# Moments per head, eight banks for the second gate, the joined operand made first and the last sigmoid behind the split, in a three-block transformer kernel

## The chip, the core and the metric

The kernel runs on one core of one Trainium2 chip. The metric is the device time of one execution in microseconds. The core has TensorE (PE, matrix products), VectorE (DVE), ScalarE (ACT), GpSimd (POOL) and SyncE (SP, which here issues the loads of the weight stream). Each engine runs its own instructions in program order and waits on semaphores for the others.

## What is computed

Three model blocks run one after the other on 256 tokens of width 1024. The change touches the second only. It has three branches on the same normalized input `h`, a gate for each, and a product that merges them (`s` = 256 tokens; `h @ w_in` is done piece by piece):

```python
h = rmsnorm(x, norm_pre) * (1.0 + scale) + shift
(aq, ak, av, ao, az, ai, af, ba, bb, bz,
 cq, ckc, cvc, cks, cvs, ckw, cvw, cg, cz, mg) = split_cols(h @ w_in + b_in)
hf = mlstm_chunkwise(...)                                  # 4 heads of 256
mu = jnp.mean(hf, axis=-1, keepdims=True)
hf = (hf - mu) * lax.rsqrt(jnp.mean(jnp.square(hf - mu), axis=-1, keepdims=True) + 1e-5)
y_a = jax.nn.sigmoid(ao) * (hf.reshape(b, s, W_A) * mlstm_norm) * jax.nn.silu(az)
u = causal_dwconv(ba * jax.nn.sigmoid(bb), conf_dw_w, conf_dw_b)     # 31 taps
y_b = jax.nn.silu(layernorm(u, conf_ln_g, conf_ln_b)) * jax.nn.silu(bz)
y_c = nsa(cq, ..., cg, ...) * jax.nn.silu(cz)              # cg: gates of the sparse attention
g = jax.nn.sigmoid(mg)                                     # three gates of 1024
merged = g[0] * (y_a @ w_branch[0]) + g[1] * (y_b @ w_branch[1]) + g[2] * (y_c @ w_branch[2])
x = x + gate * rmsnorm(merged @ w_out, norm_post)
```

## The kernel before

**Weights.** All large weights come as one stream of tiles (128 x 1024 fp32, 512 KB) into a ring of 8 slots, loaded by SP. To keep fp32 accuracy a tile is cut in two: ACT rounds it into one of four `ring_high` buffers (L480, `round_tile`, which waits until the tile four places back has been used by PE), and DVE subtracts that from the tile in place, giving `ring_low` (L486, `split_tile`, which waits for the rounding). A product is then three matmuls, high by low, low by high, high by high (L554 to L556). `round_through(A, g)` and `split_through(V, g)` do this for all tiles up to `g` that have not been done; where they are called in ACT's and DVE's programs sets when. Some tiles are used whole, by fp32 matmuls without a split (the compression weights, the narrow gate product).

**Products.** `Proj` makes n products of 24 matmuls, one per weight tile, into PSUM banks taken in turn from `banks`. Product j waits for its split tile and, from the second use of a bank, until the result in it has been read (`out.at(j - nb)`). `on_act` and `on_dve` round or split two tiles ahead (`AHEAD = 2`) of the product that they read. `hand_over` in the constructors records who frees each bank for the next user.

**Second block, in PE's order.** The conformer's first products; the mLSTM (`Mlstm`): scores, transposed weights and values of four heads, then five tiles of compression weights (`comp.pe_first(T, 0, 5)`, L2449), then the transposes of the normalized head rows (`t_y`, L1046, which wait for all eight rows of `normed`; from the fifth column on each also waits for DVE to have read the bank, L2811), then the gates `g_ao` and `g_az`; `Merge` 0 (gate product `p_mg`, branch product `p_w`); the conformer's end (`Conformer`: `p_bz`, sums, layer norm); `Merge` 1; the sparse attention (`Nsa`); `Merge` 2, whose gate products stand in `Nsa`; then the output product.

- In `Mlstm.dve` four `weigh` and four `out` steps take turns with taps of the conformer's convolution (`conv.dve(V, 3)`). Behind them come two splits (`g_ao.proj.g + 1`), then for eight half rows `bn_stats` (L2796) and `bn_aggr` (L2798), `rs` (L2800, with a square root on ACT, L2710), the normalization (L2806), two more splits (`g_ao.proj.g + 3`), and the column scaling (L2811). `values(h)` on PE waits for `out(h - 2)`, whose bank it writes.
- In `Conformer.act` and `Conformer.dve` the layer norm is a chain: mean, centering, squares, `rs`, square root, scaling (L2950), silu (L2931), times `silu_bz` (L2953). Tiles up to `next_tile + 3`, that is tiles 0 to 3 of the second gate, are rounded and split inside the chain, ahead of `rs`.
- In `Merge` ACT first rounds the branch `y` into `split_high` (L1068) with DVE's half (L1073) behind it, then reads the gate's products through a sigmoid (`func_of`, L2363); DVE multiplies the branch product with the gate (L2881) and adds it to `merged` (L2883).
- In `Nsa.dve` the values `vs`, `vw` of two attention windows (L3100, L3104) get biases from the single row buffer `c.row`, which POOL refills (`RowLoad`, L510) once the last reader is done. The joined operand `h` (high plus low half of the input, L3105) is made behind `vw`; it feeds the narrow product `p_cg` (L900). DVE then waits for the next row (`r_cg`), splits a tile and makes `gates` (L3110); PE's compressed scores (L3028) wait for that, and a softmax chain follows on DVE and ACT beside the next four products.
- In `Nsa.act` the third gate's eight products are copied with their bias one by one during the attention (L3088) and pass through one sigmoid over all of them (L3092) behind it, ahead of `Merge` 2's split.

Of the kernel before, what the change touches and what calls it, by code (L numbers as in the profile page):

```python
# [7 lines left out]
F32 = mybir.dt.float32  # L8
# [312 lines left out]
class Signal:  # L321


    def __init__(self, nc, name):
        self.sem, self.n = nc.alloc_semaphore(name), 0
# [2191 lines left out]
class Mlstm:  # L2517
# [140 lines left out]
    def act(self, A):  # L2658
# [43 lines left out]
        for h in range(4):  # L2702
# [2 lines left out]
            A.activation(self.sT[b][:, :, :].rearrange("p t s -> p (t s)"), c.ps[4 + b][:, :],  # L2705
                         ACT.Copy).then_inc(self.copied.sem, 1)
            A.activation(self.den[:, h, 2:4], self.den[:, h, 0:2], ACT.Abs).then_inc(self.abs.sem, 1)
        c.round_through(A, self.g_ao.proj.g + 1)
        A.wait_ge(*self.var.end())
        A.activation(self.rs[:, :], self.rs[:, :], ACT.Sqrt).then_inc(self.root.sem, 1)  # L2710
        c.round_through(A, self.g_ao.proj.g + 3)
# [3 lines left out]
    def dve(self, V):  # L2715
# [48 lines left out]
        def weigh(h):  # L2764
            V.wait_ge(*self.exp.at(2 * h + 1))
            V.wait_ge(*self.scored.at(h))
            for k in range(NT):
                V.tensor_tensor_reduce(self.wt[h][:, k, :], c.ps[h][:, k * S:(k + 1) * S], self.wt[h][:, k, :],
                                       1.0 / 16.0, 0.0, ALU.mult, ALU.add,
                                       self.den[:, h, k:k + 1]).then_inc(self.weighted.sem, 1)  # L2770
# [14 lines left out]
        for h in range(4):  # L2785
            conv.dve(V, 3)
            weigh(h)
        for h in range(4):
            conv.dve(V, 3)
            out(h)  # L2790

        c.split_through(V, self.g_ao.proj.g + 1)
        V.wait_ge(*self.out.end())
        for i in range(8):
            x = self.hr[:, i % 2, (i // 2) * S:(i // 2 + 1) * S]
            V.bn_stats(self.st6[:, i, :], x).then_inc(*v.tick())  # L2796
            V.wait_ge(*v.last())
            V.bn_aggr(self.mv[:, i, :], self.st6[:, i, :]).then_inc(*v.tick())  # L2798
        V.wait_ge(*v.last())
        V.tensor_scalar(self.rs[:, :], self.mv[:, :, 1], NORM_EPS, None, ALU.add).then_inc(self.var.sem, 1)  # L2800
        V.wait_ge(*self.root.end())
# [17 lines left out]
class Merge:  # L2819


    def __init__(self, c, b, y, merged, h_ready, y_ready, sg=None, sg_ready=None, comp=None):

        self.c, self.b, self.merged = c, b, merged
        top = c.top
        self.sg = sg if sg is not None else c.room("sig_mg", [P, KT, S])
        self.ys = c.pair("split", KT)
        self.split = Split(c, KT, self.ys, lambda j: y[:, j, :], y_ready)
        self.comp, banks = comp, (0, 1, 2) if comp else (0, 1, 2, 3)
        self.p_mg = Proj(c, KT, c.ht, h_ready, banks=banks) if sg is None else None  # L2830
        if comp:
            comp.more(3)
        self.sg_ready = sg_ready or self.p_mg.out.at
        self.p_w = Proj(c, KT, self.ys, self.split.low.end(), by="dve", banks=banks)
        self.merged_to = c.span("merged", KT if b else 0)
        c.top = top
# [12 lines left out]

    def act(self, A):  # L2850
        self.split.act(A)
        if self.p_mg:
            func_of(self.p_mg, A, ACT.Sigmoid, col(self.c, "bin_mg", 8 * self.b, 8), lambda j: self.sg[:, j, :])
        if self.comp:
            self.c.round_through(A, self.p_w.g + 3)
            self.comp.act_gelu(A)
        self.p_w.round_ahead(A)
        if self.comp:
            self.comp.act_hidden(A)

    def dve(self, V, conv=None):
        c, sg, merged = self.c, self.sg, self.merged
        if self.comp:
            c.split_through(V, self.p_mg.g + 1)
        self.split.dve(V)
        if self.p_mg and conv:
            split_with(self.p_mg, V, conv)
        if self.comp:
            c.split_through(V, self.p_w.g + 1)
            conv.dve(V, 10)  # L2870
        for j in range(KT):
            if conv:
                conv.dve(V, 4)
            c.split_through(V, self.p_w.g + j + AHEAD)
            V.wait_ge(*c.done(self.p_w.g + j))
            V.wait_ge(*self.sg_ready(j))
            ps = self.p_w.product(j)
            if self.b == 0:
                V.tensor_tensor(merged[:, j, :], ps, sg[:, j, :], ALU.mult).then_inc(self.p_w.out.sem, 1)
            else:  # L2880
                V.tensor_tensor(sg[:, j, :], ps, sg[:, j, :], ALU.mult).then_inc(self.p_w.out.sem, 1)  # L2881
                V.wait_ge(*self.p_w.out.at(j))
                V.tensor_tensor(merged[:, j, :], merged[:, j, :], sg[:, j, :], ALU.add).then_inc(self.merged_to.sem, 1)  # L2883


class Conformer:
# [32 lines left out]
    def act(self, A):  # L2919
        c, acc = self.c, self.start.acc  # L2920
        func_of(self.p_bz, A, ACT.Silu, col(c, "bin_bz", 0, 8), lambda j: self.sz[:, j, :])
        self.comp.act_made(A)
        for j in range(KT):
            A.wait_ge(*self.centered.at(j))
            A.activation(self.start.pad[:, j, 0:S], acc[:, j, :], ACT.Square).then_inc(self.squared.sem, 1)
        c.round_through(A, self.next_tile + 3)
        A.wait_ge(*self.var.end())
        A.activation(self.rs[:, :], self.rs[:, :], ACT.Sqrt).then_inc(self.root.sem, 1)
        for j in range(KT):
            A.wait_ge(*self.scaled.at(j))  # L2930
            A.activation(self.y[:, j, :], acc[:, j, :], ACT.Silu, scale=col(c, "lng", j),  # L2931
                         bias=col(c, "lnb", j)).then_inc(self.silu.sem, 1)

    def dve(self, V):
        c, v, acc, conv = self.c, self.c.v, self.start.acc, self.start.conv
# [12 lines left out]
        V.wait_ge(*v.last())  # L2948
        for j in range(KT):
            V.tensor_tensor(acc[:, j, :], acc[:, j, :], self.rs[:, :], ALU.mult).then_inc(self.scaled.sem, 1)  # L2950
        for j in range(KT):
            V.wait_ge(*self.silu.at(j))
            V.tensor_tensor(self.y[:, j, :], self.y[:, j, :], self.sz[:, j, :], ALU.mult).then_inc(self.out.sem, 1)  # L2953


class Nsa:
# [105 lines left out]
    def act(self, A):  # L3062
# [25 lines left out]
                    A.activation(self.sg[:, i, :], ps, ACT.Identity, bias=bias[:, i:i + 1]).then_inc(p.out.sem, 1)  # L3088

        self.attn.act(A, between=between)  # L3090
        A.wait_ge(*self.between[7].out.end())
        A.activation(self.sg[:, :, :], self.sg[:, :, :], ACT.Sigmoid).then_inc(self.funcs.sem, 1)  # L3092

    def dve(self, V):
        c, v, N = self.c, self.c.v, self.N_CMP
        V.tensor_scalar(self.bias_q[:, :], col(c, "bin_cq", 0, 8), -P ** -0.5, None, ALU.mult).then_inc(self.bias_made.sem, 1)
        self.p_cks.split_ahead(V)
        V.wait_ge(*self.r_cvs.end())
        for t, at, ps in self.w_cvs.on_dve(V):
            V.tensor_tensor(self.vs[:, t, at:at + 256], ps, c.row[:, at:at + 256], ALU.add).then_inc(self.w_cvs.out.sem, 1)  # L3100
# [1 line left out]
        V.wait_ge(*self.r_cvw.end())  # L3102
        for t, at, ps in self.w_cvw.on_dve(V):
            V.tensor_tensor(self.vw[:, t, at:at + 256], ps, c.row[:, at:at + 256], ALU.add).then_inc(self.w_cvw.out.sem, 1)  # L3104
        V.tensor_tensor(self.h[:, :, :], c.ht[0][:, :, :].bitcast(F32), c.ht[1][:, :, :].bitcast(F32),  # L3105
                        ALU.add).then_inc(self.joined.sem, 1)
        V.wait_ge(*self.r_cg.end())
        ps = self.p_cg.on_dve(V)
        for t in range(NT):
# [45 lines left out]
class SecondBlock:  # L3155
    def __init__(self, c, params):
# [15 lines left out]
        self.ms = c.pair("split", KT)  # L3172
        self.nsa = Nsa(c, self.y, self.sg, ready, self.mlstm.comp)
        self.nsa.over_all = self.merge1.end()
        self.merge2 = Merge(c, 2, self.y, self.merged, ready, self.nsa.out.at, self.sg, self.nsa.sg_ready)
        self.r_norm = RowLoad(c, "npost")
        self.split = Split(c, KT, self.ms, lambda j: self.merged[:, j, :], self.merge2.merged_to.at)
        self.acc = Accumulate(c, self.ms, KT, self.split.low.at)
# [1215 lines left out]
```

## Time and profile before

| | |
|---|---|
| time, median of 3 runs | 3365.03 us (3364.28 to 3365.14) |
| the profiled execution | 3364.09 us, span 3362.3 us |
| mean granted TensorE clock | 0.992 |
| PE busy | 3238.4 us, 96% |
| PE weight loads busy | 2847.8 us, 85% |
| DVE busy | 2313.4 us, 69% |
| ACT busy | 1873.7 us, 56% |
| POOL busy | 390.9 us, 12% |

The profiled execution is one more execution than the three of the median. Busy times are unions over an engine's instructions; matmuls are pipelined, so PE's busy time counts overlapping matmuls once. The second block lies between about 790 and 1390 us of the span. "Granted clock" is the share of TensorE's 2.4 GHz that the chip allowed in a stretch; it is 1.00 or, for short stretches, 0.50 (1.2 GHz), and a stretch that holds both has a value between.

### The profile page before, as it was taken

To read this page: it belongs to the slowest core of one execution; us is meant where nothing else is said; L and a number is where in the kernel's file an instruction comes from. 1 tells how busy PE (TensorE), PEld (TensorE's weight loads), DVE (VectorE), ACT (ScalarE), POOL (GpSimd) and SP (SyncE) were. 2 spreads that over 40 slices of the span, in tenths; PEclk is the share of its full clock that TensorE was granted. 3 is DMA by queue.
4 is the path that set the end of the run, shared out by engine and by line. 5 is a ranking of instruction groups with operands and counts; after the bars stand their busy time and mean duration, and the time that the engine had idled before them with its cause. 6 is when DMAs were issued, how large, how long until landed. Compare 5 with 4: busy or idle time off the path is not lost.

```text
span 3362.3 us, 61353 instructions
## 1 busy us (share of the span) xinstructions
PE 3238.4 (96%) x19666; PEld 2847.8 (85%) x19666; DVE 2313.4 (69%) x4737; ACT 1873.7 (56%) x3496; POOL 390.9 (12%) x518
## 2 busy tenths in 40 slices
PE   7899999999989999999999989999999999989999
PEld 7789987998978898889888878888789888878887
DVE  4666665665989645675888896666746888896665
ACT  4653355444624545555666695555655666785554
POOL 0200020000000000001333350000001333330000
PEclk9999999999999999999999999999999999999999
DMA  6245553555546452545555505555535555416554
GB/s 227 69 157 183 186 173 108 199 183 179 173 133 201 151 182 79 180 137 177 186 184 185 187 1 187 193 193 193 169 104 182 184 184 187 138 33 206 193 193 150
DMA packets 149257, 547.16 MB, mean 163 GB/s; under 512 B 16650, under 2 KB 16698, under 8 KB 148608
## 3 DMA queue, kind: packets, MB, share of 16 engines
q1 hardware_dynamic: 143136, 521.21, 45.8%
q0 software_dynamic: 5984, 24.08, 2.1%
q8 instruction: 92, 1.51, 0.2%
q14 instruction: 45, 0.37, 0.0%
HBM read 542.01 MB, written 3.20 MB: 162 GB/s over the span
## 4 chain that ended last, share of the span: by engine, by line
PE 62%; issue 20%; DVE 7%; ACT 6%; POOL 4%; POOLq 0%; ACTq 0%; DMA 0%; DVEq 0%
PE bank L554 18%; PE bank L556 17%; PE bank L555 17%; POOL parts L3963 4%; ACT first_hot_gated L4102 2%; DVE ring_low L486 2%; PE bank L1278 1%; PE bank L2248 1%; PE bank L636 1%; ACT ring_high L480 1%; PE bank L4021 1%; PE bank L1426 1%; DVE acc L2320 1%; PE bank L2449 1%; PE bank L1415 1%
## 5 line engine op out<-in xcount | busy, mean ns | idle before, releaser
L486 DVE TENSOR_TENSOR ring_low<-ring,ring_high 128x1024 fp32r<-128x1024 f32 x943 | 1144.1, 1222 | 472.9 <-ACT ring_high L480 468.1
L480 ACT ACTIVATE ring_high<-ring 128x1024 fp32r<-128x1024 f32 x943 | 981.0, 1051 | 106.6 <-PE bank L556 84.5
L3998 PE MATMUL bank<-h_feat,ring_high 128*128 128x512 f32 x2048 | 723.9, 399 | 0.0
L554 PE MATMUL bank<-h_feat,ring_high 128*128 128x256 f32 x1984 | 572.7, 289 | 19.0 <-DVE ring_low L486 14.9
L3999 PE MATMUL bank<-h_feat,ring_low 128*128 128x256 f32 x2048 | 575.3, 281 | 0.0
L555 PE MATMUL bank<-h_feat,ring_low 128*128 128x256 f32 x1984 | 565.4, 285 | 0.0
L556 PE MATMUL bank<-h_feat,ring_high 128*128 128x256 f32 x1984 | 565.4, 285 | 0.0
L554 PE MATMUL bank<-ring_low,hid_high 128*128 128x512 f32 x1280 | 499.5, 390 | 5.2 <-DVE hid_low L4250 3.6
L556 PE MATMUL bank<-ring_high,hid_high 128*128 128x512 f32 x1280 | 499.5, 390 | 0.0
L555 PE MATMUL bank<-ring_high,hid_low 128*128 128x512 f32 x1280 | 499.3, 390 | 0.0
L3998 PEld LDWEIGHTS bank<-h_feat,ring_high 128*128 128x128 f32 x2048 | 385.0, 188 | 96.1
L554 PEld LDWEIGHTS bank<-h_feat,ring_high 128*128 128x128 f32 x1984 | 383.9, 194 | 28.8 <-DVE ring_low L486 17.5
L3999 PEld LDWEIGHTS bank<-h_feat,ring_low 128*128 128x128 f32 x2048 | 387.3, 189 | 0.0
L555 PEld LDWEIGHTS bank<-h_feat,ring_low 128*128 128x128 f32 x1984 | 384.3, 194 | 2.5
L556 PEld LDWEIGHTS bank<-h_feat,ring_high 128*128 128x128 f32 x1984 | 383.8, 193 | 0.0
L3963 POOL TENSOR_TENSOR parts<-parts 128x256 f32<-128x256 f32 x256 | 235.8, 921 | 606.0 <-ACT parts L4069 606.0
L4115 ACT ACTIVATE hid_high<-H 128x256 fp32r (+1 forms) x256 | 106.6, 418 | 338.0 <-PE bank L556 333.9
L554 PEld LDWEIGHTS bank<-ring_low,hid_high 128*128 128x128 f32 x1280 | 240.8, 188 | 54.8 <-issue 6.7
L556 PEld LDWEIGHTS bank<-ring_high,hid_high 128*128 128x128 f32 x1280 | 240.3, 188 | 50.8
L555 PEld LDWEIGHTS bank<-ring_high,hid_low 128*128 128x128 f32 x1280 | 240.4, 188 | 48.4
L4069 ACT ACTIVATE parts<-bank 128x512 f32<-128x512 f32 x256 | 152.6, 596 | 215.3 <-PE bank L3999 215.3
L4250 DVE TENSOR_TENSOR hid_low<-H,hid_high 128x256 fp32r<-128x256 f32 x256 | 108.6, 425 | 163.4 <-ACT hid_high L4115 163.4
(562 smaller groups left out, 4232.7 us busy)
## 6 DMA issues: line engine op xcount, KB each, us to landing
ring<-stream SPq DMA_DIRECT2D x994, 512.0 KB, 3.3
row<-rows POOLq DMA_DIRECT2D x15, 512.0 KB, 5.5
bias_c<-bias_by_distance POOLq DMA_DIRECT2D x1, 3072.0 KB, 21.2
x_kept<-x_tok POOLq DMA_DIRECT2D x2, 1024.0 KB, 5.9
x_tok<-x_kept POOLq DMA_DIRECT2D x2, 1024.0 KB, 6.0
bias_a<-bias_by_distance POOLq DMA_DIRECT2D x1, 1536.0 KB, 15.7
x_tok<-x POOLq DMA_DIRECT2D x1, 1024.0 KB, 5.6
mem<-mem POOLq DMA_DIRECT2D x1, 1024.0 KB, 10.3
```

The source lines that it names most:

```text
L480: A.activation(self.high[:, g % HIGH, :], self.ring[:, g % RING, :], ACT.Copy).then_inc(self.rounded, 1)
L486: V.tensor_tensor(self.low[:, g % RING, :], self.ring[:, g % RING, :], self.high[:, g % HIGH, :].bitcast(F32), ALU.subtract).then_inc(self ...
L554: T.matmul(out, lh, rl, start=start, stop=False, **kw)
L555: T.matmul(out, ll, rh, start=False, stop=False, **kw)
L556: return T.matmul(out, lh, rh, start=False, stop=stop, **kw)
L3963: G.tensor_tensor(parts[:, 0, :], parts[:, 0, :], parts[:, 1, :], ALU.add).then_inc(self.summed.sem, 1)
L3998: T.matmul(out[:, :], wh[:, at], c.ht_both[:, :, n, :], start=n == 0, stop=False, skip_group_check=True)
L3999: ins = T.matmul(out[:, 0:S], wl[:, at], c.ht[0][:, n, :], start=False, stop=n == KT - 1, skip_group_check=True)
L4069: A.activation(self.parts[k % 2][:, :, :].rearrange("p n s -> p (n s)"), c.ps[k % 4][:, :], ACT.Copy).then_inc(self.parted.sem, 1)
L4102: ins = A.activation(self.gated[b % self.SETS][:, k, :], self.hot[b % self.SETS][:, 0, :, k], ACT.Copy, scale=self.sel[:, part(i, BANKS * ...
L4115: A.activation(self.hid[0][:, k % 4, :], src, ACT.Copy).then_inc(self.high.sem, 1)
L4250: V.tensor_tensor(self.hid[1][:, k % 4, :], src, self.hid[0][:, k % 4, :].bitcast(F32), ALU.subtract).then_inc(self.low.sem, 1)
```

## The change

Nothing that PE issues is changed; only the banks of one set of products differ on it. On DVE and ACT work changes place:

- mLSTM: `bn_stats` and `bn_aggr` of head h - 1 are done ahead of `out(h)`, both statistics of a head before its two aggregates; the rounding and the splitting up to `g_ao.proj.g + 1` ahead of them are gone, so the calls for `+ 3` do all four tiles.
- Second gate (`Merge` 1): `p_mg` gets all eight banks. Its tile 4 is rounded behind the conformer's square root, tile 5 between the fourth and the fifth silu, tile 6 behind the eighth; DVE splits tile 4 behind the scaling, tile 5 between the fourth and fifth product with `silu_bz`, tile 6 behind the eighth. Tile 7 is rounded and split directly behind the split of `y`.
- Sparse attention: `h` is made ahead of `vs`.
- Last sigmoid: it moves from the end of `Nsa.act` into `Merge` 2 (`late`), behind the split of `y` and the rounding up to `p_w.g + 3`.

```diff
@@ Mlstm.act
             A.activation(self.den[:, h, 2:4], self.den[:, h, 0:2], ACT.Abs).then_inc(self.abs.sem, 1)
-        c.round_through(A, self.g_ao.proj.g + 1)
         A.wait_ge(*self.var.end())
@@ Mlstm.dve
+        def moments(h):
+            V.wait_ge(*self.out.at(h))
+            for i in (2 * h, 2 * h + 1):
+                V.bn_stats(self.st6[:, i, :], self.hr[:, i % 2, h * S:(h + 1) * S]).then_inc(*v.tick())
+            V.wait_ge(*v.last())
+            for i in (2 * h, 2 * h + 1):
+                V.bn_aggr(self.mv[:, i, :], self.st6[:, i, :]).then_inc(*v.tick())
+
         for h in range(4):
             conv.dve(V, 3)
+            if h:
+                moments(h - 1)
             out(h)
-
-        c.split_through(V, self.g_ao.proj.g + 1)
-        V.wait_ge(*self.out.end())
-        for i in range(8):
-            x = self.hr[:, i % 2, (i // 2) * S:(i // 2 + 1) * S]
-            V.bn_stats(self.st6[:, i, :], x).then_inc(*v.tick())
-            V.wait_ge(*v.last())
-            V.bn_aggr(self.mv[:, i, :], self.st6[:, i, :]).then_inc(*v.tick())
+        moments(3)
         V.wait_ge(*v.last())
@@ Merge
-        self.p_mg = Proj(c, KT, c.ht, h_ready, banks=banks) if sg is None else None
+        self.p_mg = Proj(c, KT, c.ht, h_ready, banks=range(BANKS) if b == 1 else banks) if sg is None else None
@@ Merge.act
         self.split.act(A)
+        if self.late:
+            self.c.round_through(A, self.p_w.g + 3)
+            self.late(A)
         if self.p_mg:
+            if self.b == 1:
+                self.c.round_through(A, self.p_mg.g + 7)
             func_of(self.p_mg, A, ACT.Sigmoid, ...)
@@ Merge.dve
         self.split.dve(V)
+        if self.b == 1:
+            c.split_through(V, self.p_mg.g + 7)
@@ Conformer.act
         A.activation(self.rs[:, :], self.rs[:, :], ACT.Sqrt).then_inc(self.root.sem, 1)
+        c.round_through(A, self.next_tile + 4)
         for j in range(KT):
+            if j == 4:
+                c.round_through(A, self.next_tile + 5)
             A.wait_ge(*self.scaled.at(j))
             A.activation(self.y[:, j, :], acc[:, j, :], ACT.Silu, ...)
+        c.round_through(A, self.next_tile + 6)
@@ Conformer.dve
             V.tensor_tensor(acc[:, j, :], acc[:, j, :], self.rs[:, :], ALU.mult).then_inc(self.scaled.sem, 1)
+        c.split_through(V, self.next_tile + 4)
         for j in range(KT):
+            if j == 4:
+                c.split_through(V, self.next_tile + 5)
             V.wait_ge(*self.silu.at(j))
             V.tensor_tensor(self.y[:, j, :], self.y[:, j, :], self.sz[:, j, :], ALU.mult).then_inc(self.out.sem, 1)
+        c.split_through(V, self.next_tile + 6)
@@ Nsa.act
         self.attn.act(A, between=between)
+
+    def act_sigmoid(self, A):
         A.wait_ge(*self.between[7].out.end())
         A.activation(self.sg[:, :, :], self.sg[:, :, :], ACT.Sigmoid).then_inc(self.funcs.sem, 1)
@@ Nsa.dve
         self.p_cks.split_ahead(V)
+        V.tensor_tensor(self.h[:, :, :], c.ht[0][:, :, :].bitcast(F32), c.ht[1][:, :, :].bitcast(F32),
+                        ALU.add).then_inc(self.joined.sem, 1)
         V.wait_ge(*self.r_cvs.end())
...
-        V.tensor_tensor(self.h[:, :, :], c.ht[0][:, :, :].bitcast(F32), c.ht[1][:, :, :].bitcast(F32),
-                        ALU.add).then_inc(self.joined.sem, 1)
         V.wait_ge(*self.r_cg.end())
@@ SecondBlock
-        self.merge2 = Merge(c, 2, self.y, self.merged, ready, self.nsa.out.at, self.sg, self.nsa.sg_ready)
+        self.merge2 = Merge(c, 2, self.y, self.merged, ready, self.nsa.out.at, self.sg, self.nsa.sg_ready,
+                            late=self.nsa.act_sigmoid)
```

## Rows read from the trace of the kernel before

**Rows 1.** PE's waits, 790 to 1400 us: waiter <- releaser: total us, times, longest
```profile
PE bank L554 <- DVE ring_low L486: 8.8, 7, 4.6
...
PE bank L554 <- DVE split_low L1073: 6.3, 2, 4.9
```
**Rows 2.** Timeline, PE, sparse branch: start us, us, line, operation [idle before <-releaser]
```profile
1231.19 5.38 PE L900 MATMUL bank<-ring,h 128*128 128x128 f32 x32 [3.05 <-DVE h L3105]
1237.24 3.72 PE L3028 MATMUL bank<-kcmpT,qT 128*128 128x16 f32 x32 [0.67 <-DVE gates L3110]
```
**Rows 3.** Windows, PE: stretch, length, PE busy (instructions), granted clock, DMA share, GB/s
```profile
967.60:974.20 6.60, 0.02 (x1) 0.81 0.49 160
974.20:981.90 7.70, 7.00 (x32) 0.50 0.01 2
1146.20:1149.10 2.90, 2.84 (x13) 0.50 0.00 0
1231.20:1234.50 3.30, 3.30 (x15) 0.51 0.51 155
1234.50:1236.60 2.10, 2.07 (x19) 1.00 0.00 0
1237.20:1240.80 3.60, 3.56 (x32) 1.00 0.78 247
1240.80:1244.70 3.90, 3.90 (x22) 0.56 0.10 41
1336.50:1340.30 3.80, 3.80 (x19) 0.55 0.00 0
```
**Rows 4.** Timeline, DVE, end of the mLSTM (columns as in rows 2)
```profile
960.62 0.88 DVE L2781 TENSOR_SCALAR h_raw<-bank,den 128x256 f32<-128x256 f32 x2
...
966.99 0.39 DVE L2796 BATCH_NORM_STATS2 bn<-h_raw 128x6 f32<-128x256 f32 x1
...
970.79 0.17 DVE L2800 TENSOR_SCALAR rs<-mv 128x8 f32<-128x8 f32 x1
...
974.07 2.35 DVE L486 TENSOR_TENSOR ring_low<-ring,ring_high 128x1024 fp32r<-128x1024 f32 x2
976.34 3.22 DVE L2811 TENSOR_SCALAR y_branch<-bank,cols 128x256 f32<-128x256 f32 x8
```
**Rows 5.** Timeline, PE, second half of the mLSTM transposes
```profile
976.87 1.97 PE L1046 MATMUL bank<-ident,h_raw 128*128 128x128 f32 x8 [0.70 <-DVE y_branch L2811]
```
**Rows 6.** Timeline, DVE, behind the conformer's norm
```profile
1140.27 2.76 DVE L1073 TENSOR_TENSOR split_low<-y_branch,split_high 128x256 fp32r<-128x256 f32 x8
1144.98 3.84 DVE L486 TENSOR_TENSOR ring_low<-ring,ring_high 128x1024 fp32r<-128x1024 f32 x3 [1.96 <-ACT ring_high L480]
```
**Rows 7.** The page's part 5, a tile's rounding: count | busy us, mean ns | idle before
```profile
L480 ACT ACTIVATE ring_high<-ring 128x1024 fp32r<-128x1024 f32 x943 | 981.0, 1051 | 106.6 <-PE bank L556 84.5
```
**Rows 8.** Timeline, PE, the first matmul of the second branch product
```profile
1159.13 0.28 PE L554 MATMUL bank<-split_low,ring_high 128*128 128x256 f32 x1
```
**Rows 9.** Timeline, POOL, the issue of the bias row for `gates`
```profile
1229.23 0.53 POOL L510 DMA_DIRECT2D row<-rows  x1 [10.98 <-DVE vw L3104]
```
**Rows 10.** Timeline, DVE, ahead of `gates`
```profile
1234.80 1.22 DVE L486 TENSOR_TENSOR ring_low<-ring,ring_high 128x1024 fp32r<-128x1024 f32 x1 [3.66 <-DMA row<-rows]
1236.61 0.49 DVE L3110 TENSOR_TENSOR gates<-bank,row 128x128 f32<-128x128 f32 x2 [0.58 <-PE bank L900]
```
**Rows 11.** Timeline, DVE, end of the sparse attention
```profile
1331.66 0.42 DVE L3150 TENSOR_TENSOR y_branch<-bank,silu_cz 128x256 f32<-128x256 f32 x1 [2.37 <-PE bank L3056]
1333.58 2.77 DVE L1073 TENSOR_TENSOR split_low<-y_branch,split_high 128x256 fp32r<-128x256 f32 x8 [1.50 <-ACT split_high L1068]
```
**Rows 12.** Timeline, ACT, end of the sparse attention
```profile
1330.04 1.28 ACT L3092 ACT_TABLE_LOAD   x1
1331.33 1.91 ACT L3092 ACTIVATE sig_mg<-sig_mg 128x2048 f32<-128x2048 f32 x1
```
**Rows 13.** Tile `row`, whole run: time from a row load's issue to its landing
```profile
DMA to landing us min/median/max: 3.8/5.5/21.1
```

More of the change, by code:

```diff
@@ L2819, with __init__ @@
 class Merge:
-    def __init__(self, c, b, y, merged, h_ready, y_ready, sg=None, sg_ready=None, comp=None):
-        self.c, self.b, self.merged = c, b, merged
+    def __init__(self, c, b, y, merged, h_ready, y_ready, sg=None, sg_ready=None, comp=None, late=None):
+        self.c, self.b, self.merged, self.late = c, b, merged, late
         top = c.top
```

## Prediction

> **What bounds the kernel now.** TensorE (PE) is busy 96% of the span, so only its idle time, or a change of its clock, can move the end. I first read PE's waits between 790 and 1400 us, the second block, which holds every edited line. Two rows there belong to edits [rows 1]: 4.6 us (the longest of seven waits for a split weight tile) in the second gate, 4.9 us (the longer of two) in front of the last branch product. A third gap, 3.05 us, stands before the joined-operand product [rows 2], and a fourth, the longest, is the 6.6 us in front of the mLSTM transposes, in which PE was busy for 0.02 [rows 3]. That view also has the granted clock. Behind each of these gaps PE ran at about 0.5 (1.2 GHz) for a while, so a gap costs more than its length. The table also shows that the clock falls late: between 967.6 and 974.2 its mean is 0.81, so 2.5 us of the 6.6 were low and the fall came 4.1 us after PE stopped. A gap can thus be paid for by what follows it. Last I followed the engines around each gap, to see what would be late next.
>
> **A, the mLSTM norm.** Each head's moments move between the `out` steps of VectorE (DVE), and the two weight-tile splits that stood ahead of the moments go behind the normalization. From the second of eight statistics, at 966.99, to `rs` at 970.79 [rows 4] seven pairs of statistic and aggregate took 0.54 us each; a head has two, and with the statistics back to back I put it at 1.0 us. The last `out` ended at 961.50; with three heads' moments ahead of it that becomes 964.5, with the fourth 965.5. The small `rs` instruction then starts at 965.55, not at 970.79 [rows 4]: 5.2 us sooner. ScalarE (ACT) no longer rounds two tiles before its square root, so its table load is out of the way. Two costs oppose this. By the code `values(3)` waits until `out(1)` has released its bank; one head's moments now precede that, so PE's five compression tiles end 1.0 us later, at 968.6. That is still before the normalized rows (974.2 - 5.2 = 969.0), so it is hidden; without that cover it costs 1.0. The second cost is not hidden. DVE had two splits between the normalization and the first `y_branch` row, 2.27 us from 974.07 to 976.34 [rows 4]; now all four stand there, another 2.27. The second half of the transposes waits for that row [rows 5], 0.70 us before. So the half starts 5.24 - 2.27 = 3.0 us sooner, not 5.2 or 6.6, and PE's new wait, about 4 us, stands in the middle of the transposes. The idle time is still long enough for the low clock of 974.2 to 981.9 [rows 3] to recur, so I take nothing for the clock (bounds: 1 us either way, an estimate: 2 us more or less at 0.5). **A: -3.0.**
>
> **B, the second gate.** Products 0 to 3 already run beside the conformer's norm; 4 to 7 waited for banks and for splits that stood behind the whole chain (first such split 1144.98, with 1.96 us of waiting for rounding before it [rows 6]). With eight banks and with tiles 4, 5 and 6 rounded and split inside the chain, PE goes on behind product 3. What goes is the 4.6 us gap [rows 1] and the low clock behind it: 2.9 us at 0.50 [rows 3] did the work of 1.45. The chain is delayed by three roundings of 1.05 us on ACT [rows 7] and three splits of some 1.15 on DVE [rows 4]: the branch split, which ended at 1143.0 [rows 6], then ends near 1146.5. The branch product would start at 1159.13 - 6.1 = 1153.0 [rows 8], so 6.5 us of gate products hide it. Tile by tile, an estimate: the `y` rows began near 1140.3 - 2.8 = 1137.5; split 4 now comes first and ends near 1138.7, split 5 in their middle near 1141.3, split 6 behind them near 1143.8, split 7 behind the branch split near 1147.6. PE asks for these at 1141.6 and then every 2.9 us: 1144.5, 1147.4, 1150.3, each at least 2.7 us later. Each of the three roundings waits for the gate product four tiles back, and silus and the branch split queue behind it on ACT; a rounding held for a us would come out of those margins. The gate's sigmoids now come late, yet no bank is needed back. **B: -6.1** (bounds -4.6 and -6.5).
>
> **C, the joined operand.** DVE makes `h` sooner, ahead of `vs` and `vw`, where it has slack, so PE starts the gate product of the sparse branch 3.05 us sooner [rows 2]. But the scores behind it wait for `gates`, and `gates` also needs a row of biases. GpSimd issues that load at 1229.23, when `vw` has let go of the row buffer [rows 9]; it lands 5.6 us later, at 1234.80, and only then does DVE split a tile (1.22 us) and make `gates`, at 1236.61 [rows 10]. Nothing of this is moved. DVE idled 0.58 us before `gates` [rows 10], and that alone is the gain in time order. The Trainium skill, "DMA: Bandwidth & Descriptors", section "Anatomy of one DMA — SWDGE (gpsimd) path", gives 2.0 us plus bytes/436e3 for such a load, an estimate of 3.2 us for this 512 KB, and by that the gain would be 2.9. The row is this very load, so the 0.58 stands.
> The rest of the gap moves to between the product and the scores. The product took 5.38 us, mostly at low clock [rows 2]; it now ends between 1231.7 and 1233.6, and the scores start at 1236.03 + 0.63 = 1236.7: 3.1 to 4.9 us of idle time directly ahead of them. Before, they ran at 1.00, 32 matmuls in 3.56 us [rows 3], 0.11 each. The product's own instructions show what the low clock does to that pace: 15 in 3.3 us at 0.51, then 19 in 2.1 us at 1.00 [rows 3], 0.22 us each against 0.11. So the scores cost up to 3.6 us more. The softmax chain that waits for them has the next four products as cover. Behind the scores PE was low anyway (0.56 over 3.9 us [rows 3]), and I keep that. Bounds: -0.6 (clock holds) to +4.7 (low 3.4 us longer). After a gap as long as those of B and the last branch, both followed by low clock, I take the full price. **C: +3.0.**
>
> **D, the last sigmoid.** ACT loaded a table (1.28 us) and ran a 1.91 us sigmoid before it split `y` [rows 12]; now the split is first, then two roundings, then the sigmoid. DVE's half of the split waited 1.5 us for ACT's and ran 1333.58 to 1336.35 [rows 11]; PE followed. What is late next is `y` itself: its last row starts on DVE at 1331.66 and takes 0.42 [rows 11]. The low half can start at 1332.0: 1.6 us sooner, not 3.2. The sigmoid ends near 1337.7 (the split's ACT half, 2.5 us from 1330.0, two roundings, 1.28, 1.91); DVE wants it for the first branch product, one product of 2.9 us behind 1334.9, that is 1337.8. It is just hidden, and were it a us late, PE's next tiles are split already. The gap shrinks from 4.9 to 3.3 us. If the clock then holds, (1 - 0.55) x 3.8 = 1.7 more is gained [rows 3]; the nearest gap, 3.05 us [rows 2], was followed by low clock, so I take none. **D: -1.6** (bounds 0 and -3.3).
>
> **Sum.** -3.0 - 6.1 + 3.0 - 1.6 = -7.7 us. The profiled execution took 3364.1 us (span 3362.3), 0.9 below the median, so it gives 3356.4, and on the median 3365.0 - 7.7 = 3357.3.
>
> **Rivals.** (1) The clock holds through C's scores: their 3.6 us are not paid, the sum is -11.3, 3353.7. For it: the fall came 4.1 us after PE stopped in A, and C's gap may be as short as 3.1. Against: the 3.05 us gap of before was followed by low clock too. (2) The low clock stays longer, 3.4 us of dense products in C: another 1.7, the sum is -6.0, 3359.0, within the noise. For it: in A the low clock lasted through all sixteen transposes and on to 981.9 [rows 3]; the scores stand where those stood. (3) The bias row lands sooner. Row loads have landed in 3.8 us at best [rows 13], 1.7 less than here; the scores then start 1.7 sooner: -9.4, 3355.6. The figure of the Trainium skill named under C points this way. This load's own 5.6 us speaks against it. (4) All four gaps vanish as the edits aim at: 6.6 + 4.6 + 3.05 + 4.9 = 19.2, with the low clock behind them, 0.5 x 7.7 + 1.45 + 1.7 + 1.7 = 8.7: 3337.1. Against it stand the four splits, the row and the last `y`. (5) Slower: the clock that falls ahead of C's scores does not return within the following eight gate products. Four such products took 1159.13 - 1146.2 - 1.45 = 11.5 us of full clock, so eight cost 23 more, less today's 1.7. It decides once some 8 us more than today are lost there, that is 16 us at 0.5; through all eight the sum is about +13.6, 3378.6. Against: in A dense matmuls ran from 978.8 (976.87 + 1.97 [rows 5]) and the clock was back at 981.9.
>
> **How the numbers follow.** Forecast 0.46, (1) 0.20, (2) 0.24, (3) 0.03, (4) 0.03, (5) 0.04. A change of 0.2%, 6.7 us, is about what a measurement can tell: faster takes the forecast, (1), (3) and (4), 0.72; same is (2), 0.24; slower is (5), 0.04. The forecast stands only 1 us beyond that line. The range reaches over (1) with D's clock bound (3352) and over (2) with A's bound and a little of B (3361.5).
>
> **What would show it.** A: `rs` near 965.5, four splits in a row behind the normalization, a wait of about 4 us for `y_branch` between two groups of eight transposes. B: no wait between gate products 3 and 4, clock 1.00 throughout, branch product some 6 us sooner. C: the 3.05 us wait for `h` gone, one of 3 to 5 us for `gates` in its place, scores in about 7 us instead of 3.6. D: a gap of about 3.3 us. The forecast is wrong if the scores keep 3.6 us, if tile 4 of the gate still waits, or if a chain hidden in B surfaces as a wait for the branch split.

## The result, and the profile after

The changed kernel took 3357.13 us (median of 13 runs, 3353.41 to 3359.17) beside 3365.51 us of the kernel before on the same chip (13 runs, 3364.18 to 3369.01): ratio 0.9974, 95% interval 0.9966 to 0.9983. It is 8.4 us or 0.26% faster, somewhat beyond the 0.2% that can be told from no change (the interval runs from 0.17% to 0.34%); forecast were 3357.3 and -7.7. The profiled execution took 3358.74 us with a span of 3356.9; mean clock 0.992 and PE's share 97%, both practically as before.

To see where the time went I compared starts of the same PE instruction, counted from the first score matmul of the mLSTM, the last thing ahead of the first edit (941.90 before, 943.71 after: that 1.8 us lies in front of all edits). Worked out from the timelines, in us, each shift against the kernel before:

```
                              before start   after start   shift
second half of transposes         976.87        975.52     -3.16
conformer's sums                 1120.38       1118.92     -3.26
second branch product            1159.13       1151.54     -9.40
narrow gate product              1231.19       1220.40    -12.61
compressed scores                1237.24       1228.75    -10.30
next four products               1240.81       1234.91     -7.71
transposes behind them           1253.88       1248.61     -7.07
last branch product              1336.50       1331.12     -7.19
end of the span                  3362.25       3356.91     -7.16
```

**A gains 3.3, B 6.1, C gives back 2.3, D is worth 0.1.** Behind the last branch product nothing more changes. PE's waits of the kernel after, 790 to 1400 us (waiter <- releaser: total us, times, longest), to set against [rows 1]:

```profile
PE bank L554 <- DVE split_low L1073: 4.7, 2, 3.3
PE bank L3047 <- DVE gates L3131: 4.6, 1, 4.6
PE bank L554 <- DVE ring_low L486: 4.2, 6, 1.1
PE bank L1046 <- DVE y_branch L2814: 3.8, 1, 3.8
```

The 4.6 us wait for a split tile in the second gate is gone, and so is the 3.05 us wait for `h`. The 4.9 ahead of the last branch product is 3.3. Two waits of 0.7 us before [rows 2, 5] have grown, with releasers that the forecast names: `y_branch` between the transposes, `gates` ahead of the scores. The timeline of PE, after (start us, us, line, operation [idle before <- releaser]), answers [rows 2, 5, 8]:

```profile
970.58 1.09 PE L1046 MATMUL bank<-ident,h_raw 128*128 128x128 f32 x8 [0.23 <-DVE h_raw L2809]
975.52 1.97 PE L1046 MATMUL bank<-ident,h_raw 128*128 128x128 f32 x8 [3.84 <-DVE y_branch L2814]
1151.54 0.28 PE L554 MATMUL bank<-split_low,ring_high 128*128 128x256 f32 x1
1220.40 3.73 PE L900 MATMUL bank<-ring,h 128*128 128x128 f32 x32
1228.75 6.32 PE L3047 MATMUL bank<-kcmpT,qT 128*128 128x16 f32 x32 [4.62 <-DVE gates L3131]
```

The narrow gate product took 3.73 us instead of 5.38, all at full clock, and the scores 6.32 instead of 3.72. The windows of PE, after (stretch, length, PE busy (instructions), granted clock, DMA share, GB/s), stand against [rows 3]:

```profile
973.50:980.30 6.80, 4.78 (x23) 0.50 0.03 11
1138.60:1151.50 12.90, 12.90 (x110) 1.00 0.59 201
1224.10:1228.75 4.65, 0.03 (x1) 1.00 0.67 211
1228.75:1234.90 6.15, 6.15 (x32) 0.56 0.26 85
1234.90:1239.70 4.80, 4.80 (x23) 0.50 0.00 0
1321.60:1325.10 3.50, 3.10 (x13) 0.51 0.00 0
1331.10:1335.30 4.20, 4.18 (x22) 0.59 0.00 0
```

Gate products 4 to 7 of the second gate now run without a pause at 1.00. The clock did not fall within the 4.65 us of idle time ahead of the scores but under the scores themselves, and stayed at 0.5 into the products behind them. There is also a low stretch, from 1321.6, that the kernel before does not have.

### The profile page after: what moved, and what is told of

Same layout as the page of the kernel before. It is cut to its first block, busy times and chain, and to the rows that moved or that the text cites. A ratio compares the mean times of both kernels' runs of the same rounds, so it can differ in the third digit from the quotient of the medians.

```text
span 3356.9 us, 61353 instructions
## 1 busy us (share of the span) xinstructions
PE 3240.6 (97%) x19666; PEld 2850.4 (85%) x19666; DVE 2311.8 (69%) x4737; ACT 1874.0 (56%) x3496; POOL 391.5 (12%) x518
## 4 chain that ended last, share of the span: by engine, by line
PE 61%; issue 21%; DVE 7%; ACT 6%; POOL 4%; POOLq 0%; ACTq 0%; DMA 0%; DVEq 0%
PE bank L554 17%; PE bank L555 17%; PE bank L556 17%; POOL parts L3985 4%; ACT first_hot_gated L4124 3%; DVE ring_low L486 2%; PE bank L1278 1%; PE bank L2248 1%; PE bank L636 1%; DVE acc L2320 1%; ACT ring_high L480 1%; PE bank L1426 1%; PE bank L1415 1%; PE bank L4043 1%; PE bank L2449 0%
```

## The experiments

Four runs each make one part of the change alone on the kernel before (A, B and C here, D in the next section). On their chip the third block, which no edit touches, took some 14 us more or less from one profiled execution to another, so their totals settle nothing of a few us. The starts of PE's instructions, counted as above, do.

**A alone** (on the kernel before)

```diff
+            if h:
+                moments(h - 1)
             out(h)
-        c.split_through(V, self.g_ao.proj.g + 1)
...
+        moments(3)
```

> Only the mLSTM part of the change (moments per head, the two early splits gone). Theory: 3.0 to 3.3 us faster than before; the 6.6 us gap ahead of the transposes is gone, but four splits in a row stand behind the normalization and a wait of 3.8 us for y_branch stands between the two groups of eight transposes. Rival, the gap counts whole: 6 us faster or more, and no wait over 1 us between the two groups.

Measured: ratio 0.9979 (0.996 to 0.9998). The second half of the transposes started 3.16 us sooner, to the hundredth what it did in the full change. PE's timeline:

```profile
977.01 1.90 PE L1046 MATMUL bank<-ident,h_raw 128*128 128x128 f32 x8 [3.85 <-DVE y_branch L2814]
```

Further on the gain is 3.63 at the second gate (1128.95 before) but 2.37 at its branch product: behind the gate's 4.6 us gap, which this kernel still has, the low clock cost a little more. The compressed scores then took 5.01 us instead of 3.72, behind the same wait of 0.67, and at the transposes behind the four products only 0.66 of the gain is left.

**B alone** (on the kernel before)

```diff
-        self.p_mg = Proj(c, KT, c.ht, h_ready, banks=banks) if sg is None else None
+        self.p_mg = Proj(c, KT, c.ht, h_ready, banks=range(BANKS) if b == 1 else banks) if sg is None else None
...
+        c.round_through(A, self.next_tile + 4)
...
+        c.split_through(V, self.next_tile + 4)
```

> Only the second gate's part (eight banks, tiles 4 to 7 rounded and split inside the conformer's chain). Theory: 6.1 us faster than before, no wait between gate products 3 and 4, clock 1.00 from there to the branch product. Rival, the delayed chain comes to light: a wait for the branch split ahead of the branch product, less than 4 us faster.

Measured: ratio 0.9989 (0.997 to 1.0009). The branch product started 6.17 us sooner. Windows of PE in this kernel:

```profile
1129.00:1153.00 24.00, 23.39 (x194) 1.00 0.47 151
1225.10:1229.00 3.90, 3.85 (x18) 0.50 0.45 134
```

The first row is the gate without its gap. The second is the narrow product behind its old gap: here it ran at 0.50 for all of these 3.9 us, where in [rows 3] it was back at 1.00 after 3.3 us. The product cost 1.3 us more for that and the scores behind it, low again for a part, 1.4 more, so 3.27 of the 6.17 us are left at the transposes. A gain at one place can be eaten by the clock at the next.

**Half of B each**

```diff
-        self.p_mg = Proj(c, KT, c.ht, h_ready, banks=banks) if sg is None else None
+        self.p_mg = Proj(c, KT, c.ht, h_ready, banks=range(BANKS) if b == 1 else banks) if sg is None else None
```

and, in the second kernel, all calls of B that round and split instead:

```diff
+        c.round_through(A, self.next_tile + 4)
...
+        c.split_through(V, self.next_tile + 4)
...
```

> The kernel before with eight banks for the second gate's products and nothing else. Theory: the gap of 4.6 us between products 3 and 4 stays as it is, since tile 4 is split behind the chain; no gain. Rival, the banks alone held the product: the gap shrinks to under 2 us.

> The kernel before with the second gate's tiles 4 to 7 rounded and split inside the conformer's chain, but with four banks. Theory: the gap between products 3 and 4 stays, 4.5 to 6 us, now ended by the sigmoid that reads bank 0 on ACT, which stands behind the split of y and tile 7's rounding. Rival, the splits alone held the product: the gap shrinks to under 2 us.

Measured (one run each): 3368.41 and 3363.91 us, beside 3364.57 of the kernel before. PE's timelines, first the banks alone, then the splits alone:

```profile
1148.38 0.58 PE L554 MATMUL bank<-h_feat,ring_high 128*128 128x256 f32 x1 [4.63 <-DVE ring_low L486]
```

```profile
1147.01 0.55 PE L554 MATMUL bank<-h_feat,ring_high 128*128 128x256 f32 x1 [5.00 <-ACT sig_mg L2363]
```

Either half leaves the gap, with one of its two releasers: with eight banks PE waits for the split tile, with split tiles it waits for the sigmoid that frees the bank. The branch product starts 0.4 and 1.7 us later than before. Only both together take it away.

**C alone** (on the kernel before)

```diff
+        V.tensor_tensor(self.h[:, :, :], c.ht[0]..., c.ht[1]..., ALU.add).then_inc(self.joined.sem, 1)
         V.wait_ge(*self.r_cvs.end())
...
-        V.tensor_tensor(self.h[:, :, :], c.ht[0]..., c.ht[1]..., ALU.add).then_inc(self.joined.sem, 1)
         V.wait_ge(*self.r_cg.end())
```

> Only the joined operand made first. Theory: slower than before by 2 to 3 us: the 3.05 us wait ahead of the gate product becomes one of 4.6 us ahead of the compressed scores (the bias row lands when it did), and the scores take 5 to 7 us instead of 3.6 at the low clock. Rival, time order alone: 0.6 us faster. Rival, the gap vanishes: 3 us faster or more.

Measured: ratio 1.0017 (0.9995 to 1.0039). PE's timeline and windows:

```profile
1237.11 6.98 PE L3028 MATMUL bank<-kcmpT,qT 128*128 128x16 f32 x32 [4.23 <-DVE gates L3110]
```

```profile
1232.90:1237.10 4.20, 0.00 (x0) 0.83 0.60 206
1237.10:1243.90 6.80, 6.79 (x32) 0.50 0.21 77
1243.90:1249.30 5.40, 5.40 (x26) 0.50 0.00 0
```

The clock fell inside the idle time, and all the scores ran at 0.50. The transposes behind the four products started 2.85 us later than before: taken by itself, part C costs time. Up to the output product that grows to 5.7, by longer low clock behind the two later gaps.

**The bias row of its own, C otherwise as changed**

```diff
-        self.r_cg = RowLoad(c, "bin_cg")
-        c.row_free = self.p_cg.out.end()
+        self.cg_row, self.l_cg = c.room("cg_row", [P, P]), c.landing()
...
-            ins = V.tensor_tensor(self.gates[:, t, :], ps[:, t, :], c.row[:, 0:P], ALU.add)
+            ins = V.tensor_tensor(self.gates[:, t, :], ps[:, t, :], self.cg_row[:, :], ALU.add)
```

> The changed kernel, with the bias row of the sparse branch's gates in a buffer of its own (128 columns) that is loaded at the start of that branch, so that it waits for no other row. Theory, the row's landing holds the gates: the wait ahead of the compressed scores falls from 4.6 us to about 1 us, the scores take 3.6 us and not 6.2, and the transposes behind the four products start 6.5 to 8.5 us sooner, counted from the start of the narrow product. Rival, something else holds the gates or slows the scores: gap or scores stay as they are, less than 3 us.

Measured: 3351.38 us, ratio 0.996 (0.9946 to 0.9974). From the start of the narrow product to the transposes it took 22.7 us; the changed kernel took 28.2, so 5.5 are saved, less than expected. PE's timeline and windows:

```profile
1224.69 5.58 PE L3047 MATMUL bank<-kcmpT,qT 128*128 128x16 f32 x32 [0.67 <-DVE gates L3131]
```

```profile
1224.70:1230.10 5.40, 5.40 (x32) 0.64 0.46 162
1230.10:1233.10 3.00, 3.00 (x15) 0.51 0.00 0
```

The wait went from 4.62 to 0.67, as it should if the late row is what `gates` waits for. But the scores still ran mostly at the low clock, so the expectation that a short wait leaves them at full clock fell. In the kernel before, the same 0.67 us stood ahead of scores at 1.00 [rows 2, 3]: this wait alone does not decide the clock, and what brought it down here the run does not show.

**Spare products in the wait** (twenty matmuls, forty instructions in the trace, whose results nobody reads; on the changed kernel)

```diff
         self.p_cg.pe(T)
+        c.spare(T, 5, 20)
```

> The changed kernel with twenty spare 128x128 matmuls on PE (their result is overwritten later) between the narrow product and the scores, some 4.4 us in the place of the idle 4.6 us. Theory, the idle time costs PE its clock: the scores start when they did, but take 3.6 us and not 6.2, at a granted clock of 1.00; the transposes behind the four products start 2.5 to 4.5 us sooner. Rival, the scores are slow for another reason (operands, memory): they keep 6 us and nothing is gained.

Measured: 3353.96 us, ratio 0.9971 (0.9961 to 0.9981). PE's timeline and windows:

```profile
1222.46 4.63 PE L449 MATMUL bank<-ident 128*128 128x128 f32 x40
1226.94 3.72 PE L3048 MATMUL bank<-kcmpT,qT 128*128 128x16 f32 x32
```

```profile
1222.50:1231.40 8.90, 8.90 (x81) 1.00 0.49 168
1231.40:1234.80 3.40, 3.40 (x18) 0.50 0.02 5
```

The scores start hardly sooner (8.05 us behind the start of the narrow product instead of 8.35) and yet take 3.72 us, not 6.32. With PE busy ahead of them their clock is full: the longer scores of C are the clock's doing, not the banks' or the data's. From the narrow product to the transposes it took 24.7 us instead of 28.2. Of the 3.5 us saved the scores are 2.6, the products behind them 0.6 and the earlier start 0.3. The last row shows a thing that the spare products did not prevent: the clock fell 0.9 us behind the scores, although PE had not paused since the narrow product began. So an idle gap is not the only thing that low clock followed here; whether the scores themselves bring it on no run separates.

**The scores into another bank** (on the changed kernel)

```diff
-        T.wait_ge(*self.p_cg.out.end())
-        T.wait_ge(*self.before_scores[0])
+        T.wait_ge(*self.before_scores[1])
...
-                ins = T.matmul(c.ps[0][:, ...
+                ins = T.matmul(c.ps[1][:, ...
```

> The changed kernel with the compressed scores in bank 1 in the place of bank 0, so that PE no longer waits for the gates to be read from bank 0; the bias row is loaded as late as before. Theory, the scores need nothing of the gates but the bank: no wait ahead of the scores, at least half of them at full clock, and the transposes behind the four products start 5.5 to 8 us sooner than in the changed kernel, counted from the start of the narrow product. Rival, the late bias row still holds PE, through the softmax weights: a wait of the same size appears ahead of those transposes, less than 2 us gained.

Measured: 3347.46 us, ratio 0.9948 (0.9933 to 0.9963). PE's timeline and window:

```profile
1222.59 3.64 PE L3046 MATMUL bank<-kcmpT,qT 128*128 128x16 f32 x32
```

```profile
1222.60:1226.10 3.50, 3.50 (x35) 1.00 0.76 243
```

The scores need nothing of `gates`; they waited because the gate product's result still lay in bank 0. In bank 1 they follow that product at once, the clock never falls, and the stretch takes 19.2 us: 9.0 less than in the changed kernel, more than the 5.5 to 8 expected, since the low clock behind the scores goes with it.

**The splits behind the first rows that PE waits for** (part A, on the changed kernel)

```diff
-        c.split_through(V, self.g_ao.proj.g + 3)
...
+            if j == 3:
+                c.split_through(V, self.g_ao.proj.g)
+        c.split_through(V, self.g_ao.proj.g + 1)
...
-        self.g_ao.dve(V, conv)
+        self.g_ao.dve(V, conv, n=3)
```

> The changed kernel with the first weight split behind the fourth y_branch row, the second behind the eighth, the other two left to the gate's own loop, and one convolution tap fewer per gate product there (they are made up at the conformer's end). Theory, the four splits in a row hold the second transposes: the wait of 3.8 us for y_branch falls under 1 us and the first gate product starts 3.5 us sooner, up to 5 where the clock then holds. Rival, VectorE is the bound from here on: the product starts sooner, but the conformer's sums start less than 1.5 us sooner, the rest lost in waits for split tiles in the gate.

Measured: 3354.93 us, ratio 0.9966 (0.9954 to 0.9978). PE's timeline:

```profile
972.43 2.63 PE L1046 MATMUL bank<-ident,h_raw 128*128 128x128 f32 x16 [0.23 <-DVE h_raw L2809]
975.75 0.39 PE L554 MATMUL bank<-h_feat,ring_high 128*128 128x256 f32 x1 [0.69 <-DVE ring_low L486]
```

Sixteen transposes in one group, at full clock, and only 0.69 us for a tile: the wait for `y_branch` was indeed the four splits in front of it. The first gate product starts 3.2 us sooner than in the changed kernel (3.5 expected). The conformer's sums start 8.0 us sooner than before, the changed kernel's 3.3. In the medians 3.0 of these 4.8 us arrive, against the repeat of the changed kernel below.

**Both, and the changed kernel once more** (the edits of the last two together; no edit)

> Both of the two edits, scores in bank 1 and y_branch ahead of the splits. Theory, they are in different stretches and add up: 9 to 13 us less than the changed kernel, 17 to 21 less than the kernel before. Rival, they share a limit (VectorE ahead of the conformer's sums): no more than the larger of the two alone.

> The changed kernel itself once more, beside the two edits. Theory: 6 to 9.5 us faster than before as measured first, the same landmarks up to the narrow product within 0.3 us; what differs from the first profile is where the low clock falls from the scores on, by up to 2 us a gap. Rival, the landmarks ahead of the narrow product differ too: then a part's gain is no property of the kernel.

Measured on the same chip: 3343.09 us, ratio 0.9938 (0.9924 to 0.9951), and 3357.96 us, ratio 0.9978 (0.9968 to 0.9988). The two edits together bring 14.9 us more than the change (9 to 13 expected), 21.3 against the kernel before (3364.41; 17 to 21 expected). Windows of PE in the kernel with both:

```profile
969.00:972.30 3.30, 2.63 (x16) 1.00 0.83 289
1217.60:1221.30 3.70, 3.70 (x35) 0.96 0.82 262
1221.30:1224.40 3.10, 3.10 (x15) 0.50 0.29 90
```

The transposes and the scores run at (nearly) full clock; a little of it is lost behind the scores, again with no pause of PE ahead. In the repeat every start up to the end of the second gate's wait shows the same shift within 0.3 us. What differs is the clock under the scores: they started 10.85 us sooner than before, not 10.30, and took longer:

```profile
1226.44 6.98 PE L3047 MATMUL bank<-kcmpT,qT 128*128 128x16 f32 x32 [3.84 <-DVE gates L3131]
```

## Why the forecast came out as it did

**A, -3.0 forecast, -3.2 at the transposes and -3.3 at the next landmark.** Each step is in DVE's timeline of the kernel after, beside [rows 4]:

```profile
967.17 0.17 DVE L2803 TENSOR_SCALAR rs<-mv 128x8 f32<-128x8 f32 x1
967.85 2.67 DVE L2809 TENSOR_SCALAR h_raw<-h_raw,mv,rs 128x256 f32<-128x256 f32 x8
970.44 4.63 DVE L486 TENSOR_TENSOR ring_low<-ring,ring_high 128x1024 fp32r<-128x1024 f32 x4
974.98 3.22 DVE L2814 TENSOR_SCALAR y_branch<-bank,cols 128x256 f32<-128x256 f32 x8
```

`rs` starts 5.4 us sooner, counted from the scores (forecast 5.2), then four splits in a row, then the rows that PE waits for. The wait stands between two groups of eight, 3.84 us (forecast about 4). The cost put at 1.0 us and called hidden was 0.9, the wait of `values(3)` for `out(1)` growing from 0.40 to 1.32, and it stayed hidden: the first transposes still waited 0.23 us for the normalized rows. A alone and the run with the splits behind those rows show both sides of it: the four splits are what kept the gain from being larger.

**B, -6.1 forecast, -6.14.** No wait between products 3 and 4, clock 1.00, and the chain stays hidden. The three splits that are woven into it each take 1.22 us on DVE, and the branch split ends at 1145.0, well ahead of the branch product at 1151.54:

```profile
1136.14 1.22 DVE L486 TENSOR_TENSOR ring_low<-ring,ring_high 128x1024 fp32r<-128x1024 f32 x1
...
1141.10 1.22 DVE L486 TENSOR_TENSOR ring_low<-ring,ring_high 128x1024 fp32r<-128x1024 f32 x1
1142.23 2.77 DVE L1073 TENSOR_TENSOR split_low<-y_branch,split_high 128x256 fp32r<-128x256 f32 x8
```

**C, +3.0 forecast, +2.3.** The mechanism is as forecast; the terms compensate each other. The order itself gave 0.9 us (-9.40 to -10.30), forecast 0.6. The scores, from their first matmul to the next product, took 6.16 us instead of 3.57, 2.6 more and not 3.6: in this execution the clock was still full when they began. The low clock then lasted on, and the four products behind cost 0.6 more, where I had taken nothing. So the step that was mis-sized is "the scores cost up to 3.6 us more": here it was 2.6 and 0.6; C alone, where the clock fell inside the idle time, had 3.2 and 0.9. Rival 1 (the clock holds) did not happen, rival 2 did in part. What the scores wait for is shown by POOL and DVE, after:

```profile
1221.64 0.53 POOL L510 DMA_DIRECT2D row<-rows  x1 [10.98 <-DVE vw L3127]
```

```profile
1226.98 1.23 DVE L486 TENSOR_TENSOR ring_low<-ring,ring_high 128x1024 fp32r<-128x1024 f32 x1 [5.63 <-DMA row<-rows]
1228.12 0.48 DVE L3131 TENSOR_TENSOR gates<-bank,row 128x128 f32<-128x128 f32 x2
```

The row landed 5.34 us after its issue, 5.57 before [rows 9, 10]. By the Trainium skill, "DMA: Bandwidth & Descriptors", section "Anatomy of one DMA — SWDGE (gpsimd) path", an estimate of 3.2 us stood against that (rival 3); this trace does not bear it out. The runs with a row of its own and with another bank show the same chain from both ends: take away the row and the wait is 0.67, take away the bank and there is none. I had followed what `gates` waits for, and not asked why the scores wait for `gates`.

**D, -1.6 forecast, -0.1 in the profiled execution: this step missed.** The gap itself did what was forecast, from 4.87 to 3.29 us, and the sigmoid is hidden: it ran 1331.95 to 1333.86 on ACT, and DVE wanted it at 1335.75. (In D alone, with the branch product at full clock, it ended at 1338.31 and was wanted at 1338.69, just hidden as forecast.) DVE's half of the split starts as soon as `y` is there:

```profile
1327.87 0.42 DVE L3171 TENSOR_TENSOR y_branch<-bank,silu_cz 128x256 f32<-128x256 f32 x1 [2.51 <-PE bank L3075]
1328.21 2.76 DVE L1073 TENSOR_TENSOR split_low<-y_branch,split_high 128x256 fp32r<-128x256 f32 x8
```

What is missing was lost in the attention ahead of it, where the forecast took nothing for the clock: behind a wait of 1.63 us that both kernels have there, the clock was at 0.51 for 3.5 us (the last row but one of the windows above), where before it stayed at 1.00. At half clock that is up to 1.7 us, and it covers the 1.5 that is lacking. PE's window before, and below it that of C alone, which does not have D's edit:

```profile
1326.90:1330.40 3.50, 3.14 (x20) 1.00 0.00 0
```

```profile
1330.80:1334.30 3.50, 3.07 (x12) 0.56 0.00 0
```

The stretch from the transposes to the last branch product shows the same over all kernels: it took 82.6 us before and 84.2 in C alone; in the kernels that have D it is 81.0 in five (D alone, the row of its own, the other bank, the other order of splits, both), and 82.5 to 82.6 in three (the changed kernel, its repeat, the spare products). So the edit is worth about 1.6 us with either clock (82.6 to 81.0, 84.2 to 82.5 or 82.6), and the low stretch costs 1.6 with the edit or without: it is not D's doing, but it took D's gain back. Part D alone, on the kernel before:

```diff
-        A.wait_ge(*self.between[7].out.end())
-        A.activation(self.sg[:, :, :], self.sg[:, :, :], ACT.Sigmoid)...
...
         self.split.act(A)
+        if self.late:
+            self.c.round_through(A, self.p_w.g + 3)
+            self.late(A)
```

> Only the last sigmoid behind the split. Theory: 1.6 us faster than before (up to 3.3 where the clock then holds), gap ahead of the third branch product 3.3 us instead of 4.9. Rival, the moved sigmoid surfaces ahead of the first gated product: no gain, and a wait of DVE for the sigmoid followed by one of PE.

Measured: ratio 0.9998 (0.9975 to 1.0022). PE's timeline and windows:

```profile
1335.56 0.36 PE L554 MATMUL bank<-split_low,ring_high 128*128 128x256 f32 x1 [3.29 <-DVE split_low L1073]
```

```profile
1327.90:1332.20 4.30, 4.28 (x26) 1.00 0.00 0
1335.50:1339.00 3.50, 3.44 (x29) 1.00 0.00 0
```

The clock held in the attention and behind the gap. The gap is 3.29 us, 1.6 shorter; counted from the transposes, the branch product starts 1.6 us sooner and ends 3.1 sooner, close to the -3.3 that the forecast bounded D with for a clock that holds. Why it falls behind the 1.63 us in four of the fourteen profiled kernels and not in the others no run here settles. The Trainium skill, "TensorE: Matmul & The Clock Gate", section "What's actually happening", says that the clock's monitor runs freely and doesn't start anew with a kernel's work, by which it would matter when a gap comes and not only how long it is; the fourteen kernels agree with that, but no run moved the gap alone.

**The total.** -3.26 - 6.14 + 2.33 - 0.12 = -7.2 us in the profiled execution, -8.4 in the medians; forecast -7.7. That it fits so well is partly luck: C came out 0.7 us cheaper than forecast and D 1.5 poorer. The parts made alone do not add up to it: from the mLSTM scores to the last branch product they gave -0.7 (A), -3.3 (B), +4.5 (C) and -1.2 (D), together -0.6, as the low clock at later places took back most of A and half of B and added to C. (The two profiled executions differ by only 5.3 us, as the mLSTM of the second started 1.8 later.) Rivals 4 and 5 did not occur: the splits, the row and the last `y` are late next, and the clock came back at 1239.7, 4.8 us into the first of the eight products.

## What to carry to other kernels

An idle gap that was moved rather than removed was paid again here where it landed: price the clock under the work that then follows it, not its length alone, and allow for one or two us at each later place where the clock can fall. Before an operand is made sooner, ask of its next consumer what else it waits for and why; here a shared bank held the scores, and giving them another bank was worth more than the edit. And order an engine's queue by who waits: two kinds of work that both wait for the same engine (splits and scaled rows) go in the order in which PE asks for them.

## What was not expected of the hardware

- In the kernel with a row of its own the clock fell about 1.5 us into the scores (1226.2), with PE idle for only 0.67 us ahead of them; in the kernel before it held through them behind the same 0.67. With the spare products in front of the scores, and with both edits, it fell at their end or just behind them though PE had not paused; with the other bank alone it did not fall. The length of a gap alone did not tell the clock behind it.
- The same gaps drew low clock of different length from one execution to another: around the scores, 10.2 us in the first profile of the changed kernel (1229.5 to 1239.7) and 13.7 in the repeat (1224.8 to 1238.5, from inside the wait).
- In the third block a group of POOL additions took 921 ns each in the kernel before and 1004 in the kernels with A, C or D alone, whose spans were up to 14 us shorter at that, most of it in the two stretches where these additions run. Page part 5 of the kernel before and of A alone; no run here shows why.

```profile
L3963 POOL TENSOR_TENSOR parts<-parts 128x256 f32<-128x256 f32 x256 | 235.8, 921 | 606.0 <-ACT parts L4069 606.0
```

```profile
L3966 POOL TENSOR_TENSOR parts<-parts 128x256 f32<-128x256 f32 x256 | 257.1, 1004 | 571.2 <-ACT parts L4072 571.2
```
